# A second key projection in the first part of a hybrid block's mixing stage: 512-column own parts and a stage step of values alone

## The chip, the cores and the metric

The kernel runs on the eight cores of one Trainium2 chip, each with its own TensorE (PE, matmuls), VectorE (DVE), ScalarE (ACT), GpSimd (POOL) and a SyncE queue (SP) that issues its loads. Each core computes 64 of the 512 output rows and holds the whole history of its rows, with no exchange between cores. The metric is the device time in microseconds of the slowest core.

## The reference

One layer: an adaptive RMS norm, one combined input projection, two kinds of heads side by side (RWKV-7 time mixing and latent attention), an output projection, and a gated MLP with a short convolution. The change is about the projections of the time-mixing heads:

```python
h = rms_norm(x, g_pre_mix[l]) * (1.0 + scale_m) + shift_m
p = h @ w_in[l]
# within the time mixer
p = p + (shift_prev(p) - p) * mu_shift
r, k, v, wd, ad, gd = jnp.split(
    p, [W, 2 * W, 3 * W, 3 * W + DECAY_LORA, 3 * W + DECAY_LORA + ICLR_LORA], axis=-1)
```

`x` is 512 x 2048, `w_in` is 2048 x 4352, and `r`, `k` and `v` are 1024 columns each: sixteen heads of 64, which the kernel treats as eight pairs of 128 columns. `k` and `v` are needed for all 512 tokens, since they enter the state, but `r` only for a core's own.

## The kernel before, in words

The mixing stage has three parts.

**First part (blocks).** `D` = 2048 input rows are sixteen tiles of 128. For each tile `n`, SyncE's queue loads two units of modulation weights (1 MB each, `load_mod`, three slots) and one *piece* of projection weights (`load_piece`, three slots). VectorE sums the modulation units (`sum_mod`, L748), ScalarE makes the normed tile (`made`, L563), VectorE masks it (`mask`, L754) in the round behind. Then TensorE runs `block(n)`. Its matmuls are true fp32, and the trace shows two records (passes) for each. Four of them (L1041) give the core's *own* columns: 1280 columns of `r`, gate and padding for the last 128 tokens, as four parts of 320 in banks 3 to 6. Four more (L1045), 512 tokens wide, give the decay and learning-rate inputs (`b_wide`, `b_small`), and the keys and values of pair 0 (`b_k`, `b_v`). Each accumulates over all sixteen blocks, so a bank is taken until the last block. `load_piece(n)` waits in the queue until block `n - 3` has ended (`block_used`), and modulation loads behind it wait with it. `piece` and the `w_raw`, `w_hi`, `w_lo` rings of the next part share memory.

**The step behind it.** Keys and values of the later pairs are projected in fp32r products (L1069): each weight unit (eight tiles of 128 x 128, 512 KB) is loaded (`load_unit`), rounded by ScalarE (`round_unit`, L554), and its remainder taken by GpSimd (`remainder`, L534); TensorE then runs three products per tile. A pair needs 96 products: units 0 and 1 for the keys (into `b_k`), units 2 and 3 for the values (into `b_v`). The 96 products of pair 1 stand in the step between the blocks and pair 0, and pair 0's own preparation is strung between them: `decay(0)` (L1078), `small(0)` (L1085 to L1090), `iclr(0)` (L1096), `spread(0)` (L1105), `rk_sum(0)` (L1110), each waiting for ScalarE or VectorE. ScalarE copies the own columns out (L630), then does the tanh and sigmoid functions, the gate's copy (`gate_kept`, L582), the root of the norms (L590), the learning-rate tanh (L596), the exponents (L602 to L606) and the identities (L573). VectorE does `keys(0)` and `values(0)` (`shifted`, L731 and L733, which copy a bank out and mix in the token before), the scan, the normed keys (L809), the tiles A, K, B and R (L834, L841, L847, L851), the bonus (L855), then `keys(1)` and `values(1)`. These copy pair 1's keys and values out of `b_k` and `b_v`. `kv` counts keys(0), values(0), keys(1), values(1) from 1 to 4.

**Pairs.** `pair(p)` begins with 64x64 products of the tiles (L1020), which write banks `b_t`, `b_x`, `b_xt` and `b_y`, then the decay product of the next pair, then the products of pair `p + 2` spread in the gaps (`fill`). Eight pairs, then latent attention, then the MLP, whose weights stream in as slots come free.

The order on each engine is written out by hand; semaphores tie the engines together.

Of the kernel before, what the change touches and what calls it, by code (L numbers as in the profile page):

```python
# [19 lines left out]
ACT = mybir.ActivationFunctionType  # L20
# [3 lines left out]
P = 128  # L24
D = 2048
T = 512
KD = D // P
# [13 lines left out]
OWN_COLS = 10 * P  # L41
PIECE = OWN_COLS + 4 * P
# [271 lines left out]
UNITS_IN = 4 * KV_STAGES + 2 + KD // 2  # L314
# [3 lines left out]
def stage_mix(nc, mem, m, d):  # L318
# [12 lines left out]
    with nc.cleanup_on_exit(), ExitStack() as ctx:  # L331
# [63 lines left out]
        OCOLS = OWN_COLS // 4  # L395
# [32 lines left out]
        def stage_unit(f, j):  # L428

            return 4 * (f - 1) + j  # L430
# [14 lines left out]
        def _(sp):  # L445
# [52 lines left out]
            for j in range(2):  # L498
                load_unit(stage_unit(1, j))
            for q in range(2):  # L500
                load_low(q)
            for j in range(2, 4):
                load_unit(stage_unit(1, j))
# [42 lines left out]
        def _(act):  # L546
# [91 lines left out]
            round_unit(stage_unit(1, 2))  # L638
# [8 lines left out]
            for f, j in ((1, 3), (2, 0), (2, 1)):  # L647
                round_unit(stage_unit(f, j))
# [75 lines left out]
        def _(dve):  # L724
# [36 lines left out]
            def keys(f):  # L761

                if f:
# [5 lines left out]
                if f < KV_STAGES:  # L769
                    shifted(k, b_k[:], 8 + f, "kv")  # L770
# [3 lines left out]
            def values(f):  # L774
# [4 lines left out]
                if f < KV_STAGES:  # L779
# [3 lines left out]
                    shifted(v[f % 2], b_v[:], 16 + f, "kv")  # L783
# [210 lines left out]
        def _(pe):  # L994
# [39 lines left out]
            def block(n):  # L1034
# [13 lines left out]
            def product(f, x):  # L1048
# [8 lines left out]
                if x % (2 * UNIT_PRODUCTS) == 0:  # L1057
                    if f < LAST_STAGE:
                        pe.wait_ge(s["kv"], 2 * (f - 1) + 1 + x // (2 * UNIT_PRODUCTS))
# [7 lines left out]
                else:  # L1067
                    k_, i = KD // 2 * (j % 2) + n // 3, n // 3
                    mm = pe.matmul((b_k if j < 2 else b_v)[:], w[:, u % 2, i * P:(i + 1) * P], h[:, k_, :],  # L1069
# [50 lines left out]
            pe.wait_ge(s["own"], 4)  # L1120
# [5 lines left out]
            for x in range(24):  # L1126
                product(1, x)
            pe.wait_ge(s["lat_ready"], 1)
            decay(0)
            for x in range(24, 36):  # L1130
                product(1, x)
            pe.wait_ge(s["latg_ready"], 1)
            small(0)
            for x in range(36, 44):
                product(1, x)
            iclr(0)
            for x in range(44, 56):
                product(1, x)
            spread(0)
            for x in range(56, 72):  # L1140
                product(1, x)
            rk_sum(0)
            for x in range(72, STAGE_PRODUCTS):
                product(1, x)
# [970 lines left out]
```

## Time and profile before

| | us |
|---|---|
| median of 3 runs | 1241.32 (1241.23 to 1246.84) |
| the profiled execution | 1243.68 |
| its span on the slowest core (core 1) | 1241.9 |
| spans of the eight cores | 1229.2 to 1241.9 |
| TensorE busy | 1095.0 (88%) |
| VectorE, ScalarE, GpSimd busy | 554.3, 318.1, 133.0 |
| granted TensorE clock, mean of core 1 | 0.943 |

The clock is given in parts of its full speed: 1.00 is 2.4 GHz and 0.50 is 1.2 GHz, its two levels. A busy time is the sum over an engine's records, and a row of the timeline merges like instructions; its last column, in brackets, is the engine's idle time before it and what ended that. All times are from the start of the span on core 1.

### The profile page before, as it was taken

The numbers are of one execution on the slowest core, as the hardware profiler recorded it, in microseconds if no ns is written. First come the engines' busy times: TensorE is split into PE (matmuls) and PEld (weight loads), VectorE is DVE, ScalarE is ACT, GpSimd is POOL, SyncE is SP. The second block draws the span as 40 slices with busy tenths as digits, with TensorE's granted clock in tenths as the row PEclk, the third lists the DMA queues.
The fourth block names the chain that finished last, engine by engine and source line by source line (L and its number), as shares of the span: only waits on it lengthen the run. The fifth ranks groups of instructions, "written<-read, shape, count | busy, mean of one in ns | idle before, by whom it ended". The sixth has DMA issues, their size and how long they took to land. (4 is left out here: it accounts for less than half of the span.)

```text
span 1241.9 us, 24634 instructions; the slowest of 8 cores (1229.2 to 1241.9 us)
## 1 busy us (share of the span) xinstructions
PE 1095.0 (88%) x11046; PEld 609.4 (49%) x11046; DVE 554.3 (45%) x892; ACT 318.1 (26%) x622; POOL 133.0 (11%) x65
## 2 busy tenths in 40 slices
PE   4477778999998999999887799977999999998885
PEld 1233346767685777777665465323333333332231
DVE  6756654777876778787753323012111111111012
ACT  3211115334342434344232223002111111111002
POOL 0411002311211111211223000000000000000000
PEclk9788889999998999999986699987999999999999
DMA  9999966365745465655652580699999999999996
GB/s 296 310 319 338 341 212 186 115 202 171 249 178 188 163 210 192 214 207 186 221 173 100 177 289 1 200 346 342 330 343 343 324 345 339 335 342 337 340 340 220
DMA packets 47945, 312.44 MB, mean 252 GB/s; under 512 B 5344, under 2 KB 5344, under 8 KB 15584
## 3 DMA queue, kind: packets, MB, share of 16 engines
q1 hardware_dynamic: 46976, 308.24, 73.9%
q10 hardware_dynamic: 864, 2.62, 0.7%
q8 instruction: 87, 1.43, 0.4%
q14 instruction: 18, 0.15, 0.0%
HBM read 309.79 MB, written 1.05 MB: 250 GB/s over the span
## 5 line engine op out<-in xcount | busy, mean ns | idle before, releaser
L748 DVE CUSTOM_DVE_ANT_0 work<-work,vec 128x2048 f32<-128x2048 f32 x96 | 244.7, 2555 | 49.4 <-DMA work<-in_w_mod 49.4
L1994 DVE SCALAR_TENSOR_TENSOR ff_gate<-banks,vec,ff_gate 128x64 f32<-128x64 f32 x88 | 24.4, 277 | 320.3 <-ACT ff_val L1901 320.2
L534 POOL TENSOR_TENSOR w_lo<-w_raw,w_hi 128x1024 fp32r<-128x1024 f32 x42 | 105.7, 2520 | 437.0 <-ACT w_hi L554 437.0
L1069 PE MATMUL banks<-h_hi,w_hi 128*128 128x512 f32 x272 | 118.7, 436 | 3.5 <-DVE z L733 1.8
L1069 PE MATMUL banks<-h_hi,w_lo 128*128 128x512 f32 x272 | 117.4, 432 | 0.0
L1069 PE MATMUL banks<-h_lo,w_hi 128*128 128x512 f32 x272 | 111.3, 409 | 0.0
L1041 PE MATMUL banks<-piece,work 128*128 128x320 f32 x128 | 52.5, 569 | 47.0 <-DVE work L754 47.0
L1795 PE MATMUL banks<-work,ff_h 128*64 128x512 f32 x352 | 86.8, 614 | 2.7 <-DMA work<-in_w_up 2.1
L1890 ACT ACTIVATE ff_u<-banks 128x512 f32<-128x512 f32 x11 | 6.6, 597 | 252.8 <-PE banks L1802 252.8
L1041 PEld LDWEIGHTS banks<-piece,work 128*128 128x128 f32 x128 | 30.5, 248 | 71.6 <-DVE work L754 40.7
L1069 PEld LDWEIGHTS banks<-h_hi,w_hi 128*128 128x128 f32 x272 | 52.2, 192 | 17.4 <-issue 7.3
L1045 PE MATMUL banks<-work,piece 128*128 128x512 f32 x128 | 60.6, 617 | 0.0
L1069 PEld LDWEIGHTS banks<-h_lo,w_hi 128*128 128x128 f32 x272 | 52.2, 192 | 14.6 <-issue 3.9
L1069 PEld LDWEIGHTS banks<-h_hi,w_lo 128*128 128x128 f32 x272 | 52.1, 192 | 13.6 <-issue 1.6
L1709 PE MATMUL banks<-work,ff_hid 128*64 128x512 f32 x192 | 45.2, 601 | 6.8 <-DMA work<-in_w_down 5.5
L1795 PE MATMUL banks<-stream_z,ff_h 128*64 128x512 f32 x192 | 48.0, 621 | 2.9 <-DMA stream_z<-in_w_up 2.9
L554 ACT ACTIVATE w_hi<-w_raw 128x1024 fp32r<-128x1024 f32 x42 | 44.2, 1056 | 21.7 <-PE banks L1045 12.8
L922 DVE COPY_PREDICATED work<-con,banks 128x512 f32<-128x512 int32 x32 | 24.1, 752 | 53.7 <-PE banks L1012 53.7
L1802 PE MATMUL banks<-work,ff_h_halo 128*32 128x256 f32 x704 | 47.4, 387 | 0.0
L1795 PEld LDWEIGHTS banks<-work,ff_h 128*64 128x64 f32 x352 | 22.2, 138 | 47.7 <-issue 42.6
L563 ACT ACTIVATE work<-z,mod,gs 128x512 f32<-128x512 f32 x16 | 13.0, 814 | 118.8 <-DVE gs L874 114.6
L657 ACT ACTIVATE z<-banks 128x512 f32<-128x512 f32 x32 | 19.1, 598 | 93.9 <-PE banks L1012 93.9
(304 smaller groups left out, 1626.6 us busy)
## 6 DMA issues: line engine op xcount, KB each, us to landing
work<-in_w_mod SPq DMA_DIRECT2D x96, 1024.0 KB, 7.3
work<-in_w_up SPq DMA_DIRECT2D x44, 1024.0 KB, 32.2
stream_z<-in_w_up SPq DMA_DIRECT2D x24, 1024.0 KB, 28.1
work<-in_w_down SPq DMA_DIRECT2D x24, 1024.0 KB, 28.7
w_raw<-in_w_in SPq DMA_DIRECT2D x42, 512.0 KB, 5.7
piece<-in_pieces SPq DMA_DIRECT2D x16, 896.0 KB, 11.3
stream_late<-in_w_up SPq DMA_DIRECT2D x10, 1024.0 KB, 26.0
stream_spare<-in_w_up SPq DMA_DIRECT2D x10, 1024.0 KB, 26.4
```

What stands on the lines that cost most here:

```text
L534: pool.tensor_tensor(m["w_lo"][:, u % 2, :], m["w_raw"][:, u % 2, :], m["w_hi"][:, u % 2, :].bitcast(F32), ALU.subtract).then_inc(s["lo_re ...
L554: act.activation(m["w_hi"][:, u % 2, :], m["w_raw"][:, u % 2, :], ACT.Copy).then_inc(s["hi_ready"], 1)
L657: act.activation(by_head(X), of_heads(3, 4 * CH), ACT.Copy).then_inc(s["xe"], 1)
L748: dve.tensor_tensor_reduce(buf[:, u % MSLOTS, :], buf[:, u % MSLOTS, :], silu[:], 1.0, vec(m, "b_mod", c), ALU.mult, ALU.add, accum_out=m[ ...
L922: dve.copy_predicated(by_head(TQ[l]), int_masks(f"m{LEVELS[l]}"), of_heads(3, 0)).then_inc(s["t"], 1)
L1041: pe.matmul(bank[3 + j][:, 0:OCOLS], h[:, OWN], w[:, j * OCOLS:(j + 1) * OCOLS], start=n == 0, stop=n == KD - 1)
L1045: mm = pe.matmul(b[:], w[:, at_:at_ + P], h, start=n == 0, stop=n == KD - 1)
L1069: mm = pe.matmul((b_k if j < 2 else b_v)[:], w[:, u % 2, i * P:(i + 1) * P], h[:, k_, :], start=k_ == 0 and n % 3 == 0, stop=k_ == KD - 1 ...
L1709: mm = pe.matmul(bank[i][HALF[h], :], lhs, stream[SLOT_OF(n)][:, cols(2 * i + h)], start=first, stop=last)
L1795: pe.matmul(bank[b][HALF[h], :], h2[:, k, :], w[:, cols(2 * x + h)], start=k == 0, stop=k == KD - 1)
L1802: mm = pe.matmul(bank[b_halo][quad(j), 0:T // 2], h2_halo[:, k, :], w[:, at_:at_ + T // 2], start=k == 0, stop=k == KD - 1)
L1994: dve.scalar_tensor_tensor(out=tile[:, j, :], in0=tokens(j)[:, b, off:off + CH], scalar=conv(n, w + tap), in1=tile[:, j, :], op0=ALU.mult, ...
```

## The change

A fifth 512-wide matmul joins each block: the keys of pair 1, into bank 6 (`b_y`). To free that bank the 1280 own columns are cut into parts of 512, 512 and 256 in banks 3 to 5. A piece grows from 14 x 128 to 15 x 128 columns. Pair 1 then needs only its two units of values, 48 products, which go into `b_k` (free since `keys(0)`), and the unit numbers move by two. `keys(1)` reads bank 6 and `values(1)` reads `b_k`. The first 64x64 products of pair 0 write bank 6, so they wait for `keys(1)` (`kv` 3); the next products, into `b_k`, wait for `values(1)` (`kv` 4). ScalarE rounds unit 2 and 3 of stage 1 where it rounded 0 and 1, and the rounding between `decay_tanh(0)` and `gate_kept(0)` is gone. The values' products are strung between pair 0's preparation in groups of 8, 8, 6, 8, 10 and the rest.

```diff
-PIECE = OWN_COLS + 4 * P
+PIECE = OWN_COLS + 5 * P
-        OCOLS = OWN_COLS // 4
+        OWN_PARTS = [slice(n, min(n + T, OWN_COLS)) for n in range(0, OWN_COLS, T)]
...
-            return 4 * (f - 1) + j
+            return 4 * (f - 1) + j - 2
...
-            for j in range(2):
+            for j in range(2, 4):
                 load_unit(stage_unit(1, j))
             for q in range(2):
                 load_low(q)
-            for j in range(2, 4):
-                load_unit(stage_unit(1, j))
...
-            round_unit(stage_unit(1, 0))
-            for n in range(4):
-                act.activation(own[:, n * OCOLS:(n + 1) * OCOLS], bank[3 + n][:, 0:OCOLS], ACT.Copy).then_inc(s["own"], 1)
-            round_unit(stage_unit(1, 1))
+            round_unit(stage_unit(1, 2))
+            for n, part in enumerate(OWN_PARTS):
+                act.activation(own[:, part], bank[3 + n][:, 0:part.stop - part.start], ACT.Copy).then_inc(s["own"], 1)
+            round_unit(stage_unit(1, 3))
...
-            round_unit(stage_unit(1, 2))
...
-            for f, j in ((1, 3), (2, 0), (2, 1)):
-                round_unit(stage_unit(f, j))
+            for j in range(2):
+                round_unit(stage_unit(2, j))
...
-                    shifted(k, b_k[:], 8 + f, "kv")
+                    shifted(k, (b_y if f == 1 else b_k)[:], 8 + f, "kv")
...
-                    shifted(v[f % 2], b_v[:], 16 + f, "kv")
+                    shifted(v[f % 2], (b_k if f == 1 else b_v)[:], 16 + f, "kv")
...
-                for j in range(4):
-                    pe.matmul(bank[3 + j][:, 0:OCOLS], h[:, OWN], w[:, j * OCOLS:(j + 1) * OCOLS], start=n == 0,
+                for j, part in enumerate(OWN_PARTS):
+                    pe.matmul(bank[3 + j][:, 0:part.stop - part.start], h[:, OWN], w[:, part], start=n == 0,
                               stop=n == KD - 1)
-                for j, b in enumerate((b_wide, b_small, b_k, b_v)):
+                for j, b in enumerate((b_wide, b_small, b_k, b_v, b_y)):
...
-                        pe.wait_ge(s["kv"], 2 * (f - 1) + 1 + x // (2 * UNIT_PRODUCTS))
+                        pe.wait_ge(s["kv"], (1, 4)[f - 1] if f <= 2 else 2 * (f - 1) + 1 + x // (2 * UNIT_PRODUCTS))
...
+            values_ahead(8)
             pe.wait_ge(s["lat_ready"], 1)
             decay(0)
...
-            for x in range(72, STAGE_PRODUCTS):
-                product(1, x)
+            values_ahead(STAGE_PRODUCTS)
...
+                if p == 0:
+                    pe.wait_ge(s["kv"], 3)
```

On TensorE, one block before:

```order
L1041 MATMUL banks<-piece,work 128x320 [waits mx_piece_loaded0,mx_masked]
L1041 MATMUL banks<-piece,work 128x320 x3
L1045 MATMUL banks<-work,piece 128x512 x4
L1041 MATMUL banks<-piece,work 128x320 [waits mx_piece_loaded1,mx_masked]
L1041 MATMUL banks<-piece,work 128x320 x3
```

And one block now:

```order
L1038 MATMUL banks<-piece,work 128x512 [waits mx_piece_loaded1,mx_masked]
L1038 MATMUL banks<-piece,work 128x512
L1038 MATMUL banks<-piece,work 128x256
L1042 MATMUL banks<-work,piece 128x512 x5
L1038 MATMUL banks<-piece,work 128x512 [waits mx_piece_loaded2,mx_masked]
```

A block keeps eight matmuls and its 1280 own columns, and has 512 more of the wide kind.

On TensorE at the start of pair 0, before (the 64x64 products, the decay product of pair 1, the first product of stage 2):

```order
L1069 MATMUL banks<-h_hi,w_lo 128x512
L1020 MATMUL banks<-z 64x64 [waits mx_kc,mx_rt,mx_bc,mx_ac]
L1020 MATMUL banks<-z 64x64 x47
L1202 MATMUL banks<-work,z 64x2
L1202 MATMUL banks<-work,z 64x64
...
L1078 MATMUL banks<-work,z 128x512 [waits mx_kk,mx_low_loaded1]
L1069 MATMUL banks<-h_hi,w_hi 128x512 [waits mx_kv,mx_lo_ready]
```

And now:

```order
L1066 MATMUL banks<-h_hi,w_lo 128x512
L1017 MATMUL banks<-z 64x64 [waits mx_rt,mx_kc,mx_kv,mx_bc,mx_ac]
L1017 MATMUL banks<-z 64x64 x47
L1204 MATMUL banks<-work,z 64x2
L1204 MATMUL banks<-work,z 64x64
...
L1075 MATMUL banks<-work,z 128x512 [waits mx_kk,mx_low_loaded1]
L1066 MATMUL banks<-h_hi,w_hi 128x512 [waits mx_kv,mx_lo_ready]
```

The wait for the keys (`mx_kv`) is new at the pair's first product; the one at the stage's first product was there and asks for one count more.

On ScalarE behind the exponents of pair 0, before:

```order
L604 ACTIVATE z<-z 128x512
L606 ACTIVATE z<-z 128x512 [waits mx_e_in]
L573 ACTIVATE z<-con 128x512
L573 ACTIVATE work<-con 128x512 x4
L554 ACTIVATE w_hi<-w_raw 128x1024 [waits mx_unit_used,mx_raw_loaded1]
L554 ACTIVATE w_hi<-w_raw 128x1024 [waits mx_unit_used,mx_raw_loaded0]
```

And now:

```order
L602 ACTIVATE z<-z 128x512
L604 ACTIVATE z<-z 128x512 [waits mx_e_in]
L571 ACTIVATE z<-con 128x512
L571 ACTIVATE work<-con 128x512 x4
L552 ACTIVATE w_hi<-w_raw 128x1024 [waits mx_unit_used,mx_raw_loaded0]
L552 ACTIVATE w_hi<-w_raw 128x1024 [waits mx_unit_used,mx_raw_loaded1]
```

The first rounding behind the identities was that of stage 1's last unit, with two more behind it; now it is that of stage 2's first unit, with one behind it.

## Rows read from the trace of the kernel before

**Rows 1.** windows by stage: us, busy time and instructions per engine, clock, DMA, GB/s
```profile
60.00:176.00 116.00, 85.54 (x205) 43.61 (x203) 76.15 (x90) 16.35 (x25) 12.62 (x9) 0.88 0.99 329
...
190.70:225.70 35.00, 29.03 (x134) 22.50 (x133) 20.33 (x31) 19.76 (x31) 12.29 (x5) 0.95 0.55 161
...
760.00:1241.00 481.00, 440.06 (x3183) 161.13 (x3181) 62.74 (x244) 62.65 (x178) 0.99 (x2) 0.97 0.92 312
```

**Rows 2.** DMA issues of the page: KB each, median us to landing
```profile
piece<-in_pieces SPq DMA_DIRECT2D x16, 896.0 KB, 11.3
```

**Rows 3.** windows of two us in the first part, same columns
```profile
58.00:60.00 2.00, 2.00 (x8) 1.21 (x7) 2.00 (x1) 0.00 (x0) 0.19 (x1) 1.00 0.12 14
...
156.00:158.00 2.00, 1.96 (x5) 0.57 (x3) 1.97 (x4) 0.08 (x1) 0.00 (x0) 1.00 0.99 332
```

**Rows 4.** timeline of TensorE in the blocks: start, us, instructions, idle before
```profile
50.22 4.60 PE L1041 MATMUL banks<-piece,work 128*128 128x320 f32 x8 [16.25 <-DVE work L754]
...
58.81 2.32 PE L1041 MATMUL banks<-piece,work 128*128 128x320 f32 x8
...
166.92 2.42 PE L1041 MATMUL banks<-piece,work 128*128 128x320 f32 x8 [2.53 <-DVE work L754]
...
176.27 4.64 PE L1041 MATMUL banks<-piece,work 128*128 128x320 f32 x8 [3.50 <-DVE work L754]
...
185.00 2.32 PE L1041 MATMUL banks<-piece,work 128*128 128x320 f32 x8
187.16 3.60 PE L1045 MATMUL banks<-work,piece 128*128 128x512 f32 x8
```

**Rows 5.** timeline of SyncE's queue and of VectorE near 160 us
```profile
157.99 0.33 SPq L458 DMA_DIRECT2D piece<-in_pieces  x1
...
161.17 2.35 DVE L748 CUSTOM_DVE_ANT_0 work<-work,vec 128x2048 f32<-128x2048 f32 x1 [2.08 <-DMA work<-in_w_mod]
```

**Rows 6.** timeline of TensorE, step ahead of pair 0
```profile
195.46 0.47 PE L1069 MATMUL banks<-h_hi,w_hi 128*128 128x512 f32 x1 [1.76 <-DVE z L733]
...
198.47 0.63 PE L1069 MATMUL banks<-h_hi,w_lo 128*128 128x512 f32 x1
...
206.26 0.27 PE L1085 MATMUL banks<-con,work 128*128 128x128 f32 x1
...
213.24 1.09 PE L1105 MATMUL banks<-con,work 128*64 128x128 f32 x16
...
220.05 0.50 PE L1069 MATMUL banks<-h_hi,w_hi 128*128 128x512 f32 x1 [1.69 <-POOL w_lo L534]
...
225.73 1.63 PE L1020 MATMUL banks<-z 64*64 64x64 f32 x96
```

**Rows 7.** timeline of ScalarE, same step
```profile
207.80 0.23 ACT L582 ACTIVATE work<-banks 128x66 f32<-128x66 f32 x1 [2.48 <-PE banks L1090]
...
210.87 0.69 ACT L596 ACTIVATE z<-banks,half 128x512 f32<-128x512 f32 x1
...
216.44 1.05 ACT L554 ACTIVATE w_hi<-w_raw 128x1024 fp32r<-128x1024 f32 x1
```

**Rows 8.** timeline of VectorE, same step
```profile
214.38 0.75 DVE L809 SCALAR_TENSOR_TENSOR z<-z,vec,banks 128x512 f32<-128x512 f32 x1 [2.32 <-PE banks L1105]
...
216.49 0.68 DVE L828 SCALAR_TENSOR_TENSOR z<-z 128x512 f32<-128x512 f32 x1
...
217.70 2.85 DVE L841 TENSOR_TENSOR z<-z 128x512 f32<-128x512 f32 x1
220.47 2.89 DVE L847 SCALAR_TENSOR_TENSOR z<-z 128x512 f32<-128x512 f32 x1
223.28 0.22 DVE L851 TENSOR_TENSOR work<-work 128x66 f32<-128x66 f32 x1
...
224.33 0.75 DVE L733 SCALAR_TENSOR_TENSOR z<-banks,vec,z 128x511 f32<-128x511 f32 x1
```

**Rows 9.** timeline of GpSimd, same step
```profile
217.57 5.23 POOL L534 TENSOR_TENSOR w_lo<-w_raw,w_hi 128x1024 fp32r<-128x1024 f32 x2 [9.80 <-ACT w_hi L554]
```

More of the change, by code:

```diff
@@ L313 @@
 LAST_STAGE = NPAIR + 1
-UNITS_IN = 4 * KV_STAGES + 2 + KD // 2
+UNITS_IN = 4 * KV_STAGES + KD // 2
 PAIR_MODS = (MODS - 2 * KD) // NPAIR
@@ L761, in keys @@
             def keys(f):
-                if f:
+                if f >= 2:
                     dve.wait_ge(s["unit_used"], stage_unit(f, 1) + 1)
@@ L1068, in product @@
                     k_, i = KD // 2 * (j % 2) + n // 3, n // 3
-                    mm = pe.matmul((b_k if j < 2 else b_v)[:], w[:, u % 2, i * P:(i + 1) * P], h[:, k_, :],
+                    mm = pe.matmul((b_k if j < 2 or f == 1 else b_v)[:], w[:, u % 2, i * P:(i + 1) * P], h[:, k_, :],
                                    start=k_ == 0 and n % 3 == 0, stop=k_ == KD - 1 and n % 3 == 2)
@@ L1119, in _ @@
                 block(n)
-            pe.wait_ge(s["own"], 4)
+            pe.wait_ge(s["own"], len(OWN_PARTS))
             for n in range(2):
@@ L1125, in _, with values_ahead @@
             pe.wait_ge(s["h_lo"], KD)
-            for x in range(24):
-                product(1, x)
+            first = [STAGE_PRODUCTS // 2]
+            def values_ahead(count):
+                for x in range(first[0], min(first[0] + count, STAGE_PRODUCTS)):
+                    product(1, x)
+                first[0] += count
+            values_ahead(8)
             pe.wait_ge(s["lat_ready"], 1)
             decay(0)
-            for x in range(24, 36):
-                product(1, x)
+            values_ahead(8)
             pe.wait_ge(s["latg_ready"], 1)
             small(0)
-            for x in range(36, 44):
-                product(1, x)
+            values_ahead(6)
             iclr(0)
-            for x in range(44, 56):
-                product(1, x)
+            values_ahead(8)
             spread(0)
-            for x in range(56, 72):
-                product(1, x)
+            values_ahead(10)
             rk_sum(0)
-            for x in range(72, STAGE_PRODUCTS):
-                product(1, x)
+            values_ahead(STAGE_PRODUCTS)
             def pair(p):
@@ L2040 @@
     pieces = np.concatenate([w[:, :1024], w[:, lo[2]:lo[3]], w[:, lo[0]:lo[1]], pad, w[:, lo[1]:lo[2]], pad,
-                             w[:, 1024:1024 + P], w[:, 2048:2048 + P]], 1).reshape(KD, P, PIECE)
+                             w[:, 1024:1024 + P], w[:, 2048:2048 + P], w[:, 1024 + P:1024 + 2 * P]], 1).reshape(KD, P, PIECE)
     parts = []
     for p in range(1, NPAIR):
-        parts += [w[:, g * 1024 + p * P:g * 1024 + (p + 1) * P] for g in range(1, 3)]
+        parts += [w[:, g * 1024 + p * P:g * 1024 + (p + 1) * P] for g in range(1 if p > 1 else 2, 3)]
     parts += [w[:, lo[4]:lo[5]], w[:, lo[5]:], w[:, lo[5]:]]
```

## The prediction

> **What bounds the kernel now.** I read the stages first, in the windows that split the span [rows 1]. Between 60 and 176 us all DMA engines are busy (share 0.99, 329 GB/s) while TensorE works 85.5 of 116 us and VectorE 76: the first part is bound by its loads, which are the modulation weights and one piece of projection weights per block. Between 190.7 and 225.7 us (the step before the first pair) DMA is at 0.55, and TensorE is busy 29 of 35 us at a mean granted clock of 0.95. After 760 us DMA is at 0.92. Those loads start when slots come free behind the mixing stage, so I let a shift of the start of pair 0 go through to the end in full. Everything the change touches lies ahead of that point, which is TensorE's first 64x64 product at 225.73 [rows 6].
>
> Second, the TensorE timeline of the blocks [rows 4]. A block of eight fp32 matmuls (sixteen records, two passes each) goes at high clock from 185.00 to 190.76. Eight passes of 320 columns take 2.16 us (185.00 to 187.16), 0.84 ns a column, so the two passes of a 512-column matmul take 0.86; I use 0.85. Blocks stand idle for the mask, thus for the loads: 3.50 us ahead of block 14. Only the last two blocks run back to back, from 176.27, because both masks come at the end of the loads. Those two are on the path and the others are not.
>
> Third, the step behind them [rows 6 to 9]. Here a chain through four engines matters: the decay product, the small products, ScalarE's two table loads, the spread, and VectorE's tiles for pair 0.
>
> **The change, term by term** (against the profiled execution, 1243.7 us around a span of 1241.9; the median shown is 1241.3, and I subtract the same amount there).
>
> *More bytes in the first part.* A piece grows from 896 KB [rows 2] by 128 columns of 128 rows of four bytes, 64 KB. Fifteen pieces stand ahead of the last modulation unit in the queue. 15 x 0.0655 MB at 329 GB/s [rows 1] is 3.0 us. It is bounded below by nothing, if the loads have slack somewhere. Share 0.99 speaks for the full 3.0.
>
> *Block 0.* SyncE's queue waits for block 0 before it can load piece 3, and the DMA engines run dry behind that: share 0.12 and 14 GB/s from 58 to 60 us [rows 3]. Block 0 ran from 50.22 to 58.81 [rows 4], and it gets one more 512-column matmul, 0.85 us at the high clock it had regained. That lengthens the gap: +0.85. For pieces 4 to 15 the same wait exists, but something is in flight when it ends. At 157.99 the piece goes out [rows 5], the stretch 156 to 158 still shows a share of 0.99 [rows 3], and the load of 1 MB that VectorE then waits for lands only at 161.17 [rows 5]. So 0.85 later costs nothing there; the cover is some 3 us of outstanding transfer.
>
> *The last two blocks.* The own columns stay 1280 in number, in three matmuls in place of four, and one 512-column matmul comes on top: 0.85 us per block, twice, +1.7. At the low clock a block would pay 1.7 by itself. I keep 1.7 in all, as block 14's low-clock stretch ends inside it (8.73 us against 5.76 for block 15 [rows 4]).
>
> *The step.* Gone are 48 of the 96 products (0.237 us each, 24 of them from 220.05 to 225.73 with the gap behind [rows 6]): 11.4 us of TensorE, and two of ScalarE's roundings, two of GpSimd's remainders and 1 MB of loads, all off the path but for one: TensorE's wait of 1.69 us for a remainder at 220.05 [rows 6]. But the products covered a chain, so the sum must follow the chain. From the end of the last block (190.76):
> - the first product starts at the same place, +4.7 (195.46), since it waits for the same remainder and for the keys' copy out of their bank;
> - eight products up to +7.7 (195.46 to 198.47, most at the low clock, [rows 6]); the decay product, two passes, 0.85 at high clock and 1.7 at low: 1.3; eight more products 1.85; the small products. ScalarE's copy of the gate came 1.54 us after their start (206.26 to 207.80 [rows 6, 7]), so it comes at +12.4. It was at +17.0 before;
> - from this copy ScalarE needs 3.76 us to the end of the learning-rate tanh (210.87 plus 0.69 [rows 7]). TensorE needs 6 + 8 products and a two-pass matmul, 4.1 us, so the spread starts at copy +4.0 where it was +5.44 (213.24). VectorE's normed keys follow 1.14 behind (214.38), at copy +5.1, and its k tile 3.32 later (217.70) [rows 8], at copy +8.4;
> - k and b tile took 2.85 and 2.89 us, against 0.68 for a tile of like shape at 216.49 [rows 8], because GpSimd's remainders ran from 217.57 for 5.23 us [rows 9] and each waited for the other. GpSimd's work starts 1.1 us after a rounding that ScalarE reaches 8.64 us after the copy (216.44 [rows 7]). That is copy +9.8, so now k and b tile come ahead of it, and take 0.61 each from start to start. The r tile starts at copy +9.7;
> - r tile, bonus and the keys of pair 1 end 1.8 us later (223.28 to 225.08 [rows 8]): copy +11.5, and TensorE may begin pair 0 at +11.6, since the new wait for those keys stands ahead of the pair (they come out of the bank that the pair writes). That is 24.0 us after the last block, where it was 35.0: -11.0.
>
> TensorE's own work (18 products and a short matmul behind the spread) ends at copy +9.6, so it now idles 2 us here: VectorE ends this wait. The keys' evacuation was hidden behind the products and is on the path now, and it is counted in the above. The values of pair 1, 1.5 us more, free their bank for the product that opens the next stage. The pair's first products and the decay product stand ahead of it (1.63 us for the former [rows 6], plus 0.85), which hides it. The remainder for unit 2 is ready at copy +12.1, ahead of its use at +14.1. SyncE's loads of the units behind are issued as their slots free, with DMA at 0.55.
>
> *Sum:* 3.0 + 0.85 + 1.7 - 11.0 = -5.4 us. 1243.7 becomes 1238.3, and the median 1241.3 becomes **1236**.
>
> **A rule weighed.** By the rows, GpSimd and a VectorE operation with two inputs in SBUF do not overlap (2.85 in place of 0.68), and by the rows alone I can't say what happens to the short r tile, which starts within 0.1 us of GpSimd's next remainder. The Trainium skill, "SBUF — State Buffer", Who interferes with whom, says that whichever of the two starts first keeps the shared port for its whole instruction and that issue order decides. By that the sum is -5.4 if the r tile is first, and -2.9 if the remainder is. The k tile's row agrees: GpSimd began 0.13 us ahead of it and it was held.
>
> **Rivals.**
> 1. *The lock falls on the r tile.* My chain puts it 0.1 us ahead of the remainder, and no term is that exact. If GpSimd is first, the r tile ends after copy +9.77 + 2.4, some 2.5 us late, and so does pair 0: -2.9, 1238.4. Against it: any term that makes TensorE's small products later moves both alike; for it: one that delays the spread alone.
> 2. *The clock stays up for the last two blocks.* Block 14 started low after 3.50 us of idle; block 13 started high after 2.53 [rows 4]. A block that is 0.85 longer, in a cadence 0.2 longer, leaves 2.85 idle, in between. At high clock block 14 saves 8.73 - 5.76 = 3.0: -8.4, 1232.9. The same time results if the loads absorb their 3.0 us.
> 3. *The load queue starves at every piece.* Twelve more pieces wait for a block's end, as block 0's did. If what is outstanding then lasts less than the block's extra 0.85 us, each wait adds it: 12 x 0.85 = 10.2, net +4.8, 1246; at low clock up to twice that, net +15, 1256. It decides from the point where under 0.85 us of transfer is in flight when SyncE waits; the window at 58 us speaks for it, the one at 156 against [rows 3].
> 4. *The products are worth their own time.* If the chain didn't bind (tiles ready earlier than I count), the step would lose 11.4 + 1.7: -7.5, 1233.8. The 3.32 and 1.8 us stretches of VectorE have no slack in them, so I give it little.
>
> **How the numbers follow.** Forecast 0.37, rival 1 0.26, rival 2 with absorbed loads 0.24, rival 3 0.07, rival 4 0.06. A measurement here tells about 0.5% from no change, 6.2 us; the line for faster is 1235.1. Rivals 2 and 4 lie beyond it, and so does a third of the forecast's own spread of 2 us to either side: 0.40. Slower by 6.2 us takes rival 3 at more than one pass each: 0.05. The rest is 0.55. The range runs from 1230 (rival 2 with the high end of the gain) to 1243 (rival 1 with low-clock prices for the two blocks, 1.7 more, and 3 us of starved loads).
>
> **What would show it.** The last mask of the first part at some 3.9 us later (block 14 begins at about 180); blocks 14 and 15 in 16.2 us; from the last block's end to the first 64x64 product 24 us, in which TensorE waits some 2 us for VectorE's shift of the keys; k and b tile at 0.7 us each, not 2.9; no wait of 1.7 us for GpSimd inside the step; pair stages and everything behind of unchanged length. I am wrong if the DMA share of 60 to 176 us falls below 0.97, if the stretch before pair 0 stays over 27 us, or if the shift of pair 0 doesn't arrive at the end.

## The result and the profile after

The changed kernel takes 1233.95 us in the median of nine runs, against 1244.01 for the kernel before in nine runs of the same measurement. The ratio is 0.9917, with a 95% interval of 0.9893 to 0.9940: by this ratio 10.3 us less, between 7.5 and 13. I had forecast 5.4 less. The direction is the forecast's, the size is about double, and the time lies inside the range. Against the bound of 0.5% it is faster, where I had held "no change" likelier.

The page of the profiled execution. The program has 48 matmuls fewer, as it should (11046 before):

```profile
span 1239.1 us, 24528 instructions; the slowest of 8 cores (1218.9 to 1239.1 us)
...
PE 1106.0 (89%) x10998; PEld 598.3 (48%) x10998; DVE 549.8 (44%) x892; ACT 316.2 (26%) x619; POOL 127.7 (10%) x63
```

This execution, at 1240.85 us, stands above the median: its slowest cores, 6 and 7, had a lower mean clock (0.93, the others about 0.95) and lost time behind the attention. So I read the gain from the starts of stages, averaged over all eight cores, where one core's clock weighs little. All in us from the start of the span; "last block" is the start of the last 512-wide record of block 15, and the differences are taken before rounding:

| mean of 8 cores | before | after | difference |
|---|---|---|---|
| start of block 14 | 175.7 | 179.9 | +4.3 |
| last block | 187.6 | 192.7 | +5.1 |
| first 64x64 product of pair 0 | 223.6 | 217.7 | -5.9 |
| last of the opening products of pair 7 | 608.9 | 602.0 | -7.0 |
| last 64x64 product of pair 7's levels | 648.7 | 638.4 | -10.3 |
| first matmul of the attention | 701.6 | 691.1 | -10.5 |

The change gave 5.9 us up to pair 0. Another 4.4 came behind it, where the diff touches no line: 1.1 between pairs 0 and 7, and 3.3 inside pair 7. That is the question for the experiments.

First the part that I had forecast. Windows of core 1, the core of [rows 1, 3, 4]: the gap behind block 0, the rest of the first part, and the step (same columns as there).

```profile
56.00:60.00 4.00, 4.00 (x9) 1.67 (x8) 3.96 (x6) 1.33 (x2) 1.40 (x1) 0.85 0.77 262
60.00:64.00 4.00, 4.00 (x11) 1.90 (x10) 4.00 (x4) 0.00 (x0) 0.00 (x0) 1.00 0.18 58
64.00:176.00 112.00, 88.05 (x191) 38.86 (x190) 69.02 (x81) 16.00 (x24) 12.60 (x9) 0.91 1.00 332
...
194.60:219.30 24.70, 18.82 (x85) 13.73 (x85) 16.06 (x32) 18.74 (x30) 6.59 (x3) 0.86 0.50 168
```

The reader sees the loads run dry once, behind block 0 (share 0.18, now after 60 us and not before), and then keep a share of 1.00 from 64 us to the end of the first part: nothing like the starving behind block 0 comes back. The step has shrunk from 35.0 us to 24.7, and TensorE is busy 18.8 of them, against 29.0 of 35 in [rows 1].

TensorE on core 1 in the last two blocks and at the step's two ends (start, us, instructions, idle before):

```profile
181.42 2.42 PE L1038 MATMUL banks<-piece,work 128*128 128x512 f32 x6 [0.94 <-DVE work L751]
183.67 4.46 PE L1042 MATMUL banks<-work,piece 128*128 128x512 f32 x10
187.96 2.31 PE L1038 MATMUL banks<-piece,work 128*128 128x512 f32 x6
190.11 4.46 PE L1042 MATMUL banks<-work,piece 128*128 128x512 f32 x10
...
199.27 0.77 PE L1066 MATMUL banks<-h_hi,w_hi 128*128 128x512 f32 x1 [1.64 <-DVE z L730]
...
219.35 1.63 PE L1017 MATMUL banks<-z 64*64 64x64 f32 x96 [1.88 <-DVE z L730]
```

Both blocks now run at the high level of the clock, 6.5 us each. In [rows 4] block 14 began at the low one, behind an idle time of 3.50 us; here only 0.94 us stands ahead of it. Pair 0 waits 1.88 us for VectorE's shift of the keys (L730), the new wait, where I had said some 2.

VectorE, ScalarE and GpSimd on core 1, same step:

```profile
212.88 0.75 DVE L806 SCALAR_TENSOR_TENSOR z<-z,vec,banks 128x512 f32<-128x512 f32 x1 [0.98 <-PE banks L1102]
...
216.20 0.69 DVE L838 TENSOR_TENSOR z<-z 128x512 f32<-128x512 f32 x1
216.80 0.69 DVE L844 SCALAR_TENSOR_TENSOR z<-z 128x512 f32<-128x512 f32 x1
217.40 0.22 DVE L848 TENSOR_TENSOR work<-work 128x66 f32<-128x66 f32 x1
...
218.45 0.75 DVE L730 SCALAR_TENSOR_TENSOR z<-banks,vec,z 128x511 f32<-128x511 f32 x1
```

```profile
207.64 0.23 ACT L580 ACTIVATE work<-banks 128x66 f32<-128x66 f32 x1 [2.49 <-PE banks L1087]
```

```profile
217.40 4.76 POOL L532 TENSOR_TENSOR w_lo<-w_raw,w_hi 128x1024 fp32r<-128x1024 f32 x2 [16.92 <-ACT w_hi L552]
```

k and b tile (L838, L844) took 0.69 us each, where [rows 8] shows 2.85 and 2.89. The r tile (L848) and GpSimd's remainder carry the same start, 217.40, and the r tile was not held: 0.22 us. On core 6 the two starts are 216.79 and 216.81, on core 0 213.90 and 213.93; on all eight cores they lie within 0.04 us of each other, and none was held. So the race that was my rival 1 was as close as my chain had it.

### The profile page after: what moved, and what is told of

Same layout as the page of the kernel before. It is cut to its first block and busy times, and to the rows that moved or that the text cites. A ratio compares the mean times of both kernels' runs of the same rounds, so it can differ in the third digit from the quotient of the medians.

```text
span 1239.1 us, 24528 instructions; the slowest of 8 cores (1218.9 to 1239.1 us)
## 1 busy us (share of the span) xinstructions
PE 1106.0 (89%) x10998; PEld 598.3 (48%) x10998; DVE 549.8 (44%) x892; ACT 316.2 (26%) x619; POOL 127.7 (10%) x63
## 3 DMA queue, kind: packets, MB, share of 16 engines
q8 instruction: 87, 1.43, 0.5%
## 5 line engine op out<-in xcount | busy, mean ns | idle before, releaser
L532 POOL TENSOR_TENSOR w_lo<-w_raw,w_hi 128x1024 fp32r<-128x1024 f32 x40 | 100.4, 2512 | 423.9 <-ACT w_hi L552 423.9
L1066 PE MATMUL banks<-h_hi,w_hi 128*128 128x512 f32 x256 | 111.2, 434 | 1.6 <-DVE z L730 1.6
L1066 PE MATMUL banks<-h_hi,w_lo 128*128 128x512 f32 x256 | 110.5, 432 | 0.0
L1066 PE MATMUL banks<-h_lo,w_hi 128*128 128x512 f32 x256 | 105.3, 411 | 0.0
L1797 PE MATMUL banks<-work,ff_h 128*64 128x512 f32 x352 | 92.6, 650 | 1.1 <-DVE ff_h L1984 0.5
L1038 PE MATMUL banks<-piece,work 128*128 128x512 f32 (+1 forms) x96 | 45.4, 615 | 45.3 <-DVE work L751 45.3
L1042 PE MATMUL banks<-work,piece 128*128 128x512 f32 x160 | 71.3, 592 | 0.0
L1038 PEld LDWEIGHTS banks<-piece,work 128*128 128x128 f32 x96 | 19.9, 220 | 76.9 <-issue 38.8
L1066 PEld LDWEIGHTS banks<-h_hi,w_hi 128*128 128x128 f32 x256 | 48.8, 191 | 14.6 <-issue 6.9
L1042 PEld LDWEIGHTS banks<-work,piece 128*128 128x128 f32 x160 | 30.5, 191 | 31.5 <-issue 30.6
L552 ACT ACTIVATE w_hi<-w_raw 128x1024 fp32r<-128x1024 f32 x40 | 42.1, 1055 | 13.0 <-PE banks L1042 11.4
```

Of the source, the lines that this page charges most:

```text
L532: pool.tensor_tensor(m["w_lo"][:, u % 2, :], m["w_raw"][:, u % 2, :], m["w_hi"][:, u % 2, :].bitcast(F32), ALU.subtract).then_inc(s["lo_re ...
L552: act.activation(m["w_hi"][:, u % 2, :], m["w_raw"][:, u % 2, :], ACT.Copy).then_inc(s["hi_ready"], 1)
L1038: pe.matmul(bank[3 + j][:, 0:part.stop - part.start], h[:, OWN], w[:, part], start=n == 0, stop=n == KD - 1)
L1042: mm = pe.matmul(b[:], w[:, at_:at_ + P], h, start=n == 0, stop=n == KD - 1)
L1066: mm = pe.matmul((b_k if j < 2 or f == 1 else b_v)[:], w[:, u % 2, i * P:(i + 1) * P], h[:, k_, :], start=k_ == 0 and n % 3 == 0, stop=k_ ...
L1797: pe.matmul(bank[b][HALF[h], :], h2[:, k, :], w[:, cols(2 * x + h)], start=k == 0, stop=k == KD - 1)
```

## The experiments

Each was measured side by side with the kernel before; stage times are means over eight cores as above. "Pair 7" is the time from the last of its opening products to the last of its level products. "Opening" is the start of a pair (L1017, L1204 here; L1020, L1202 before). The lines L1012, L1009 and L1001 hold a pair's 64x64 level products (before, after and with other pieces of the helper); L1082 to L1089 are `small`. In the kernels with added lines the opening's L1204 is L1210 or L1212, and in light_loads L1203.

### The two halves of the change alone

**step_only** keeps the changed step and leaves the first part almost as before; the bank of pair 1's keys gets one product in block 0, so these keys are not those of the reference.

```diff
-PIECE = OWN_COLS + 5 * P
+PIECE = OWN_COLS + 4 * P
...
+                if n == 0:
+                    pe.matmul(b_y[:], w[:, OWN_COLS + 2 * P:OWN_COLS + 3 * P], h, start=True, stop=True)
-                for j, b in enumerate((b_wide, b_small, b_k, b_v, b_y)):
+                for j, b in enumerate((b_wide, b_small, b_k, b_v)):
```

> The change without its price in the first part: the pieces stay at 896 KB and the fifth wide matmul of a block is made for block 0 alone, with the pair 0 keys' weights, so pair 1's keys are not those of the reference. The theory of the prediction (the step before pair 0 costs 11.0 us less and everything behind it keeps its length) says 11 us under the kernel before, about 1233. The rival theory (TensorE's instruction stream is 96 instructions shorter ahead of the pairs, so its fetches fall at other places, and the pair stages lose some 4.5 us of stalls that no semaphore ends) says 15 to 16 us under it, about 1228.5, with pair 0's start 11 us earlier and the rest gained in the pairs.

Measured: 1238.71 against 1252.31 us, ratio 0.9874 (0.9842 to 0.9906), 15.8 us less. The step took 25.0 us from the last block to pair 0 (before 36.0), the forecast's 11, and pair 7 took 37.3 (before 39.7). So a gain beyond 11 is there without the larger first part. This kernel's TensorE program is shorter than either kernel's in the blocks too, so it does not say yet what about the step does it.

**first_part** is the converse: the kernel before with three own parts, the fifth matmul and the larger piece, and its step untouched.

```diff
-PIECE = OWN_COLS + 4 * P
+PIECE = OWN_COLS + 5 * P
...
-                for j, b in enumerate((b_wide, b_small, b_k, b_v)):
+                for j, b in enumerate((b_wide, b_small, b_k, b_v, b_y)):
```

> The first part of the change alone: pieces of 960 KB, own columns in three banks, a fifth wide matmul per block into bank 6 that nobody reads; the step with its 96 products is as before. Prediction's terms: 3.0 for the bytes, 0.85 for block 0, 1.7 for the last two blocks, +5.5 on a core whose clock is the same, +4 to +5 if the clock stays up in the last blocks as in the profile after; about 1249. If every piece starved the load queue: +10 and more, 1254. The number of TensorE instructions is that of before, so the fetch theory adds nothing here and expects its stalls at the places of before (pairs 2, 3 and 7).

Measured: 1255.91 us, ratio 1.0017 (0.9991 to 1.0043), +2.1 us, between -1.1 and +5.4. The last block came at 196.0, against 190.2 in before_pad40 below, whose first part is that of the kernel before and which ran beside it on the same chip: +5.8. Nothing like the 10 us and more of a queue that starves at every piece appears, in the time or in the trace. Pair 7 stayed at 39.7 us. How much of the 5.8 arrives at the end this run leaves unclear: the interval just misses my 5.55.

### TensorE's stalls with no semaphore behind them

Comparing the two traces group by group, I found TensorE standing still in the middle of a group of alike products, with nothing named but "issue". In the kernel before, on core 3, inside pair 7 (timeline of TensorE, then the DMA queues from 612 to 616 us: packets, MB, share):

```profile
614.27 0.46 PE L1012 MATMUL banks<-z,work 64*64 64x64 f32 x15
616.16 0.47 PE L1012 MATMUL banks<-z,work 64*64 64x64 f32 x17 [1.44 <-issue]
```

```profile
q1 hardware_dynamic: 246, 1.46, 94.4%
q8 instruction: 1, 0.02, 1.5%
```

The same group in the changed kernel, core 3:

```profile
605.56 0.69 PE L1009 MATMUL banks<-z,work 64*64 64x64 f32 x32
```

The 32 products run through. The queue named "instruction" has this row on the page of either kernel (share 0.5% after):

```profile
q8 instruction: 87, 1.43, 0.4%
```

1.43 MB in 87 packets is 16.4 KB each. The Trainium skill, "Runtime: NRT & Kernel Launch", Instruction fetch mechanics, says that instructions are refilled in 16 KiB blocks of 256 through a DMA queue of the sequencer's own, and that this is mostly hidden. The packet size agrees; whether it is hidden is the question here. My theory from here on: TensorE now and then waits for its next block of instructions, since that packet stands among heavy loads, and where the short products lie in relation to block ends decides what it costs. The change takes 48 matmuls and their 48 weight loads out of the stream ahead of pair 0, 96 instructions, and so moves every later block end by 96. (A block end is from here on the end of such a run of instructions, not of a block of the first part.) If blocks hold 256, adding 160 must act like taking 96 away. The rival theory is that pair 7 is shorter for another reason, such as its loads' new timing.

**pad24** puts 96 instructions back into the changed kernel: 24 small matmuls (64x64, true fp32, four instructions each) into a bank that nobody reads, behind the last product of the step.

```diff
+            def padding(count):
+                pe.wait_ge(s["kv"], 2)
+                for i in range(count):
+                    o, h = HALF[i % 2], HALF[i % 2]
+                    pe.matmul(b_v[o, 0:CH], con(m, "eye", CH)[h], con(m, "below", CH)[h], start=True, stop=True)
...
             values_ahead(STAGE_PRODUCTS)
+            padding(24)
```

> The changed kernel with 24 fp32 64x64 matmuls more (96 instructions of TensorE) into a free bank, in the 2 us in which TensorE waits for the keys ahead of pair 0. TensorE's instruction stream from pair 0 on stands again where it stood in the kernel before. Fetch theory: the stalls come back at the places of before (the 64x64 products of pair 7, the small products of pair 2, the opening of pair 3), and the time is only 6 us under the kernel before, about 1238. Theory of the prediction with luck in the clock: no difference from the changed kernel, 10 us under the kernel before, 1234.

**before_pad40** does the opposite: 160 instructions of useless work added to the kernel before.

```diff
+            def padding(count):
+                pe.wait_ge(s["kk"], 1)
+                for i in range(count):
+                    o, h = HALF[i % 2], HALF[i % 2]
+                    pe.matmul(b_wide[o, 0:CH], con(m, "eye", CH)[h], con(m, "below", CH)[h], start=True, stop=True)
...
+            padding(40)
```

> The kernel before with 40 fp32 64x64 matmuls more (160 instructions), in the 1.7 us in which TensorE waits for a remainder. Modulo 256 instructions (16 KB, one fetch) its stream from pair 0 on stands as in the changed kernel. Fetch theory: 4 to 5 us faster than the kernel before, 1239.5, with pair 0's start where it was and the stalls of pair 7 gone. Otherwise: the same as before or up to 0.5 us slower, 1244.

Measured: pad24 1247.69 us, ratio 0.9934 (0.9897 to 0.9972); before_pad40 1248.18, ratio 0.9969 (0.9951 to 0.9987). The first time settles nothing, as its interval overlaps that of the change. The second does: the kernel before becomes 3.9 us faster (1.6 to 6.1) by 40 matmuls that compute nothing. And the traces agree. TensorE's idle times ended by nothing ("issue"), core 3, from pair 0 to the attention; us in total, times, longest. The kernel before:

```profile
PE banks L1012 <- issue: 3.2, 2, 1.7
PE banks L1202 <- issue: 2.4, 1, 2.4
PE banks L1085 <- issue: 1.6, 1, 1.6
```

The kernel after:

```profile
PE banks L1204 <- issue: 5.4, 1, 5.4
...
PE banks L1084 <- issue: 1.0, 1, 1.0
```

before_pad40:

```profile
PE banks L1210 <- issue: 2.1, 1, 2.1
PE banks L1087 <- issue: 1.8, 1, 1.8
```

pad24:

```profile
PE banks L1212 <- issue: 2.4, 1, 2.4
PE banks L1009 <- issue: 2.3, 2, 1.7
...
PE banks L1082 <- issue: 0.6, 1, 0.6
```

The kernel before has three sites: `small`, an opening, and the levels of pair 7 (L1012). pad24 has the same three, with pair 7 at L1009. The changed kernel and before_pad40 have only the first two kinds. The length of pair 7 goes with that: 39.7 and 39.2 us with the stalls, 36.4 and 36.5 without. From pair 0 to the attention before_pad40 takes 475.0 us, where the kernel before takes 478.0.

pad24 shows something else too. On cores 6 and 7, whose mean clock was 0.93, GpSimd began 0.2 us ahead of VectorE's b tile, and b and r tile were both held. Core 6:

```profile
219.06 2.86 DVE L844 SCALAR_TENSOR_TENSOR z<-z 128x512 f32<-128x512 f32 x1
221.85 2.36 DVE L848 TENSOR_TENSOR work<-work 128x66 f32<-128x66 f32 x1
```

```profile
218.84 2.54 POOL L532 TENSOR_TENSOR w_lo<-w_raw,w_hi 128x1024 fp32r<-128x1024 f32 x1 [17.04 <-ACT w_hi L552]
```

The padding stands behind this place. What differs is TensorE: from 209 to 214 us its granted clock was 0.81 and not 1.00, and the spread began 4.75 us behind the gate's copy in place of 4.1, while GpSimd kept its 9.8. From the copy to pair 0 these two cores took 16.9 us, the six others 11.7. So part of pad24's time is not that of its padding.

**pad12 and pad40** take other shifts in the changed kernel, 48 and 160 instructions (offsets of -48 and +64 against the kernel before).

```diff
             values_ahead(STAGE_PRODUCTS)
+            padding(12)
```

> The changed kernel with 12 fp32 64x64 matmuls (48 instructions) in TensorE's idle time ahead of pair 0. Fetch theory: the stream is half way between that of before and that of the changed kernel, the stalls that no semaphore ends move to still other places, by 48 instructions earlier in the work than in the changed kernel, and their sum is another; the unpadded places (the small products of pair 4, the opening of pair 5) are free of them or nearly so. Against it: the stalls stay at these places.

> The changed kernel with 40 fp32 64x64 matmuls (160 instructions) ahead of pair 0, about 1.4 us of work in 2 us of idle time. Fetch theory: stalls at places 160 instructions earlier in the work than in the changed kernel, neither those of before nor of the changed kernel; pair 7 between 36 and 40 us by where its fetch falls. Time within 4 us of the changed kernel to either side. Against it: pair lengths as in the changed kernel.

Measured: pad12 1231.87 us, ratio 0.9921 (0.9893 to 0.9948), pair 7 at 36.5; pad40 1238.27, ratio 0.9972 (0.9953 to 0.9990), pair 7 at 40.9. The two differ by 6.4 us in the medians and by 28 small matmuls, which cost 0.4 us in the step (25.8 against 25.4). So what the other matmuls cost is not their own time.

In the table the stalls are the idle times ended by "issue" between pair 0 and the attention, of each group that has one of 0.5 us or more; "opening" is the pair behind whose opening products an instruction block ends.

| kernel | offset of TensorE's stream | opening | pair 7, us | stalls, us per core |
|---|---|---|---|---|
| before; first_part | 0 | 3 | 39.7; 39.7 | 7.3; 7.4 |
| pad24 | 0 | 3 | 39.2 | 6.7 |
| after; after_again | -96 | 5 | 36.4; 36.3 | 5.1; 4.0 |
| late_wait; lock | -96 | 5 | 36.6; 37.1 | 5.7; 5.8 |
| before_pad40 | +160 | 5 | 36.5 | 5.0 |
| pad12; late_pad12 | -48 | 4 | 36.5; 36.8 | 5.6; 4.7 |
| step_only | -156 | 6 | 37.3 | 4.2 |
| pad40 | +64 | 7 | 40.9 | 6.8 |
| light_loads | 0 | 3 | 36.6 | 0.9 |

**Where the stalls lie.** The records allow a sharper test than the shifts. I numbered TensorE's matmul, weight load and semaphore records from the first one on. The thirteen traces hold 239 stalls of 0.5 us or more, on all cores together, and every one comes at number 186, 187 or 188 of a run of 256. None lies ahead of pair 0 or behind the start of the attention. A pair has 907 matmuls, as many loads and 24 semaphore records, 1838 in all, which is seven times 256 and 46 more. So a shift of 48 moves the stall behind an opening by one pair: pair 3 at offset 0, pair 4 at -48, pair 5 at -96, and pair 7 at +64, which is -192.

Where a block ends decides what it costs. In the twelve traces with heavy loads 5504 block ends fall into the pair stages, and only 236 stall. Of the 232 that fall 100 to 139 matmul records behind the start of a pair, just behind its 96 opening products, 205 stall. So the fetch is mostly hidden here too, and where it isn't the place is known.

The packets fit as well. The instruction packet that landed last before TensorE resumed is, in all 239 cases, the one of the block that it is about to enter, and it had landed 0.9 to 1.6 us before. Its own transfer is no longer than others (about 1 us), but it began late: at the median stall of either kernel only 7 to 10 records before the block's end, where the median over all blocks is about 200. None of the 5951 packets of the pair stages began more than 300 records ahead. The 5.4 us on core 3 of the changed kernel read so (TensorE stood from 487.76 to 493.12): the packet ran from 490.67 to 491.59.

**light_loads** tests the other half of the theory, that heavy loads are what makes a fetch late: the kernel before, its program as it was, with the modulation loads behind the first part cut to an eighth.

```diff
-                sp.dma_start(buf[:, u % MSLOTS, :], d["w_mod"][u]).then_inc(s[f"mod_landed{u % MSLOTS}"], 16)
+                wide = D if u < 2 * KD + MSLOTS else D // 8
+                sp.dma_start(buf[:, u % MSLOTS, 0:wide], d["w_mod"][u][:, 0:wide]).then_inc(s[f"mod_landed{u % MSLOTS}"], 16)
```

> The kernel before, with the modulation units of the pair stages loaded to an eighth (128 KB in place of 1 MB; the rest of the slot keeps old values, so the last four modulation rows are wrong). TensorE's instruction stream is untouched. If the stalls that no semaphore ends are instruction fetches that queue behind the 1 MB loads, they shrink to under 0.5 us each at the same places, 7.3 us in total per core become 1 or less, and pair 7 takes 36 to 37 us in place of 39.8 up to its last level. If they have nothing to do with the loads, they keep their 1.4 to 4 us.

The rest of each slot keeps old values, so this kernel's result is wrong.

Measured: 1240.51 against 1242.10 us, ratio 0.9960 (0.9917 to 1.0004), no difference that can be told. The trace is clear, though: the stalls fell from 7.3 to 0.9 us per core at the same offset, and on core 3 this alone is left of them beside the openings of 0.2:

```profile
PE banks L1203 <- issue: 0.2, 1, 0.2
```

Three other cores (0, 4 and 7) keep one stall each, of 1.8 to 2.1 us, at the same opening of pair 3. The instruction packets began earlier: at the median 0.4 us behind the end of the block before, where the kernel before has 1.7. Pairs 0 to 7 took 378.0 us (385.3) and pair 7 36.6 (39.7). Of these 7.3 us between pairs 0 and 7, the stalls make 4.3; the rest I can't assign. The attention began 9.9 us earlier; from there to the end this profile has 536.8 us where that of before has 534.2, and why so little of the 9.9 shows in the timed runs stays open.

### The step's two near misses

**lock** moves one rounding ahead of the identities, so that GpSimd begins its remainder earlier and meets VectorE's tiles again.

```diff
+            round_unit(stage_unit(2, 0))
             for dst in TQ:
                 identity(dst, "eye_kept")
-            for j in range(2):
-                round_unit(stage_unit(2, j))
+            round_unit(stage_unit(2, 1))
```

> The changed kernel with ScalarE's rounding of stage 2's first unit ahead of the five identities in place of behind them, so that GpSimd's remainder starts some 2.2 us earlier, about 7.6 us after the gate's copy, and still runs when VectorE comes to the k tile at copy +8.5. If an operation with two inputs in SBUF waits for GpSimd's whole instruction, the k tile takes 2 us in place of 0.68, b and r tile follow it, and pair 0 starts 1.4 to 1.9 us later (26.5 us after the last block where the changed kernel has 25.0, mean of the cores). If they overlap freely, 25.0. The time is 0 to 2 us over the changed kernel's, hardly to be told from it; the trace decides.

Measured: 1235.84 us, ratio 0.9954 (0.9931 to 0.9976), and pair 0 at 27.9 us behind the last block, not 25.0. VectorE on core 0:

```profile
217.65 2.44 DVE L820 SCALAR_TENSOR_TENSOR work<-work,vec,z 128x66 f32<-128x66 f32 x1
...
221.22 0.68 DVE L838 TENSOR_TENSOR z<-z 128x512 f32<-128x512 f32 x1
```

GpSimd on core 0:

```profile
217.64 2.37 POOL L532 TENSOR_TENSOR w_lo<-w_raw,w_hi 128x1024 fp32r<-128x1024 f32 x1 [14.77 <-ACT w_hi L552]
```

I had named the wrong victim. GpSimd came 0.01 us ahead of the short `own_rk` operation (L820), which took 2.44 us in place of 0.29; the k tile ran free at 0.68. From the gate's copy to pair 0 these cores took 13.8 us, against 11.7 in the changed kernel: a price of 2.1. On cores 6 and 7 it was the operation ahead of it (L815) that was held, 2.79 us in place of 0.69, and the price was 2.9. The rest of the difference in the step, 0.5 us, is a later copy. Rival 1 had 2.5 us for a short operation caught so. The Trainium skill, "SBUF — State Buffer", Who interferes with whom, says that the first to issue keeps the shared port for its whole instruction. The trace agrees where the order is clear: GpSimd was 0.12 to 0.15 us ahead of the k tile in the kernel before and 0.2 ahead of the b tile in pad24, and both were held. Inside 0.01 us the starts do not tell who wins. In lock a lag of 0.01 us meant 2.44 us, but on core 4 of pad40 VectorE's r tile began 0.01 us behind GpSimd too and was not held:

```profile
214.16 0.22 DVE L848 TENSOR_TENSOR work<-work 128x66 f32<-128x66 f32 x1
```

```profile
214.15 4.79 POOL L532 TENSOR_TENSOR w_lo<-w_raw,w_hi 128x1024 fp32r<-128x1024 f32 x2 [16.69 <-ACT w_hi L552]
```

One difference is that the b tile was still running there (213.56 for 0.68 us), while in lock VectorE had just ended an operation; that this decides is not shown.

**late_wait** lets the pair's first two groups of 64x64 products run ahead of the new wait, which only the third group's bank needs.

```diff
+                if p == 0:
+                    pe.wait_ge(s["kv"], 3)
                 of_channels((b_xt, b_y), 0, Kc, Ac)
...
-                if p == 0:
-                    pe.wait_ge(s["kv"], 3)
```

> The changed kernel with TensorE's new wait for pair 1's keys moved behind the first two groups of pair 0's 64x64 products, which write other banks; only the third group writes the bank that the keys come out of. If VectorE's keys end the wait (prediction), TensorE does 1.0 us of products in its idle time, and pair 0's own products end 0.9 to 1.0 us earlier; 1 us under the changed kernel at best, 0.1%. If the tiles themselves end it, nothing.

Measured: 1233.27 us, ratio 0.9930 (0.9908 to 0.9953). TensorE on core 0, the opening in two pieces:

```profile
216.72 1.16 PE L1017 MATMUL banks<-z 64*64 64x64 f32 x64 [0.29 <-DVE work L848]
218.21 0.69 PE L1017 MATMUL banks<-z 64*64 64x64 f32 x32 [0.33 <-DVE z L730]
```

Counted from the gate's copy, which leaves out what the clock does to the first products, the opening starts 1.6 us earlier on every core (10.1 against 11.7), waits again for the keys in its middle, and ends 1.0 us earlier (12.3 against 13.3), as expected. In the time this is no gain that can be told. **late_pad12** joins it with the better padding:

```diff
+                if p == 0:
+                    pe.wait_ge(s["kv"], 3)
                 of_channels((b_xt, b_y), 0, Kc, Ac)
...
+            padding(12)
```

> The changed kernel with both small edits: TensorE's wait for the keys behind the first two groups of 64x64 products, and 12 matmuls (48 instructions) of padding in its idle time. Pair 0's products end 0.5 to 1 us earlier; the stalls of the fetches are those of pad12. 0 to 1.5 us under the changed kernel, at most 0.1%; a version that beats both only if the intervals part. Against it: the padding fills the idle time that the later wait would have used, and nothing is gained.

**after_again** is the changed kernel once more, beside it, with no edit.

```diff
 (no line differs from the changed kernel)
```

> The changed kernel once more, beside late_pad12 on the same chip: 0.9917 of the kernel before in the first measurement, its interval 0.9893 to 0.9940. Fetch theory and stage sums: pair 0 starts 5 to 6 us earlier and the pairs are 4 to 5 us shorter, 0.991 to 0.993. If the first measurement was helped by luck in the clock alone, it falls back to 0.9955, the prediction's -5.4 us.

Measured: after_again 1233.11 us, ratio 0.9942 (0.9913 to 0.9970), and late_pad12 1233.22, ratio 0.9923 (0.9896 to 0.9950). The intervals overlap each other and that of the change: no version beats it that I can show. after_again also repeats the stages, 25.2 us to pair 0 and 36.3 in pair 7.

## Why the prediction was right up to pair 0, and wrong behind it

- **Bytes and block 0** (+3.85): block 14 began 4.3 us later, within half a microsecond. The gap behind block 0 holds the surplus. Its window now reaches a share of 0.18 over four us. My test line for the loads, a share under 0.97 from 60 to 176 us, was just not crossed on this core (0.97), and it came that close only because the gap itself moved behind 60 us; from 64 us on the share is 1.00.
- **Last two blocks** (+1.7): mis-sized, as a mean +0.8. Where block 14 ran at the high clock in both kernels (cores 2, 4 and 6) the term is exact, +1.7. On core 1 it even turned round, from 14.49 to 13.15 us, because block 14 now starts at the high clock: rival 2's mechanism, and so its sign on that core. Block 14 also went from the low to the high clock on cores 0, 3 and 7, and on core 5 the other way. The idle time ahead does not settle it: block 14 began low on core 5 after 2.44 us and high on core 6 after 2.43.
- **The step** (-11.0): -11.0. The chain held link by link on core 1, counted from ScalarE's copy of the gate at 207.64: spread +4.1 (forecast 4.0), normed keys +5.2 (5.1), k tile +8.6 (8.4), GpSimd +9.8 (9.8), pair 0 +11.7 (11.6). The copy itself came at +13.1 behind the last block and not +12.4, as all eight first products ran at the low level. Rival 4, the products at their own time, would have been -13.1.
- **Rival 1** did not happen in the changed kernel, where the two starts lay within 0.04 us; lock shows the price of one operation held so, 2.1 to 2.9 us. In pad24 its condition came true on two cores, a delay of the spread alone, and cost 5.2 us, as the b tile was caught with the r tile. **Rival 3** is refuted by the share of 1.00 and by first_part.
- **The step that failed** is the premise, "a shift of the start of pair 0 go through to the end in full", with "pair stages and everything behind of unchanged length". Pair 0 moved by 5.9 us, but the pairs behind it became 4.4 us shorter. Of this, 3.3 lie in pair 7. TensorE's idle times for its instructions fell there from 2.0 to 0.3 us, and its waits for GpSimd by 0.2. The remaining 1.5 us are products that ran longer before: the mean granted clock in pair 7 was 0.88 before and 0.93 after. On cores 5 and 6 of the kernel before it fell around the stall itself. The long form of pair 7 comes back at the kernel before's offset (pad24, first_part) and goes at +160 as at -96 (before_pad40), while the rest of the program stays. It also goes, at the old offset, when loads are light.

What stays open: the other 1.1 us, between pairs 0 and 7, lies within what these kernels scatter there (382.9 to 385.9 us in all but pad24 and light_loads); the stalls in that stretch account for 0.3 of it.
## What to carry to other kernels

When a chain through several engines covers the work that you take out, sum the chain and not the work: 11.4 us of products and a wait of 1.69 went, and 11.0 us came back. Before you trust a prediction or a measurement under 0.5%, look for idle times ended by "issue" inside groups of short matmuls: adding or removing instructions upstream moves them, and here that was worth 3 to 4 us beside the change's own 5.9. Counting the stream modulo 256 tells where they will go. And where two operations of VectorE and GpSimd start within 0.1 us of each other, treat both outcomes as possible and price the worse one: a lower clock on TensorE alone turned it on two cores of pad24.

## What I had not expected of the hardware

TensorE can run out of instructions. In the kernel before it stood some 7 us per core for that between pair 0 and the attention, in stalls of up to 4.6 us, with the DMA engines heavily used by loads, and 0.9 us with light ones; the longest stall of the changed kernel was 5.4 us. The stalls come at a fixed place in each 256 instructions, and nearly only where that place falls just behind 96 short products in a row. Forty useless matmuls took 3.9 us (1.6 to 6.1) off the kernel before. And an operation of VectorE that GpSimd holds off can take 2.44 us in place of 0.29, with starts that differ by no more than the trace resolves.
